# Weight streaming with five raw buffers and five high-part buffers instead of six and four

**Trace summary.** One profiled execution on the slowest core, in us unless ns is written; L12 is line 12 of the kernel. 1 busy time (PEld: TensorE's weight loads), 2 busy tenths in 40 slices (PEclk: granted clock), 3 DMA queues, 4 the chain that ended last, 5 costly groups with the idle time before them and its releaser, 6 DMA issues.

```text
span 1420.7 us, 16829 instructions; the slowest of 8 cores (1392.7 to 1420.7 us)
## 1 busy us (share of the span) xinstructions
PE 1266.7 (89%) x6798; PEld 931.8 (66%) x6798; DVE 1048.8 (74%) x1134; ACT 805.0 (57%) x824; POOL 24.0 (2%) x48
## 2 busy tenths in 40 slices
PE   6899999789999998997999999999499888887766
PEld 3576978577788797976997677677355545455333
DVE  4775885856667788777677786577679898888777
ACT  4554554664646456567545666556555656566665
POOL 2000000000000000000000000000000000000000
PEclk9999998998678698999999999999899899998999
DMA  9956756857667778597456989899999999999994
GB/s 295 340 210 227 251 215 207 267 208 237 213 235 246 229 227 280 181 325 250 178 215 192 341 282 342 272 296 340 334 342 342 340 342 343 340 329 336 347 330 193
DMA packets 56145, 391.43 MB, mean 276 GB/s; under 512 B 6592, under 2 KB 6766, under 8 KB 11100
## 3 DMA queue, kind: packets, MB, share of 16 engines
q1 hardware_dynamic: 52916, 377.36, 78.8%
q0 software_dynamic: 3152, 13.00, 2.7%
HBM read 385.46 MB, written 4.87 MB: 275 GB/s over the span
## 4 chain that ended last, share of the span: by engine, by line
PE 57%; DVE 16%; DMA 15%; ACT 7%; issue 4%; SPq 0%; DVEq 0%; ACTq 0%
DMA raw<-in_w_rest 11%; DVE wL L1583 10%; PE B L807 7%; PE B L804 7%; PE B L824 6%; PE B L825 5%; PE B L828 5%; ACT wH L1236 5%; DMA raw<-in_w_heads 4%; PE B L929 3%; PE B L951 3%; PE B L988 2%; PE B L1028 1%; PE B L905 1%; PE B L1069 1%
## 5 line engine op out<-in xcount | busy, mean ns | idle before, releaser
L1583 DVE TENSOR_TENSOR wL<-raw,wH 128x2048 fp32r<-128x2048 f32 (+1 forms) x340 | 766.2, 2277 | 173.0 <-ACT wH L1236 172.6
L1236 ACT ACTIVATE wH<-raw 128x2048 fp32r<-128x2048 f32 (+1 forms) x340 | 639.7, 1898 | 177.8 <-DMA raw<-in_w_rest 75.0
L807 PE MATMUL B<-wL,XA 128*84 128x512 f32 (+1 forms) x708 | 205.7, 415 | 22.1 <-DVE wL L1583 21.2
L804 PE MATMUL B<-wH,XA 128*84 128x512 f32 (+1 forms) x708 | 207.5, 417 | 19.2 <-ACT wH L1236 12.4
L807 PEld LDWEIGHTS B<-wL,XA 128*84 128x84 f32 x708 | 110.5, 161 | 93.8 <-DVE wL L1583 41.3
L804 PEld LDWEIGHTS B<-wH,XA 128*84 128x84 f32 x708 | 107.8, 162 | 75.7 <-issue 20.6
L824 PE MATMUL B<-hH,wH 128*128 128x264 f32 x384 | 105.4, 307 | 7.2 <-issue 7.2
L825 PE MATMUL B<-hL,wH 128*128 128x264 f32 x384 | 103.7, 303 | 0.0
L824 PEld LDWEIGHTS B<-hH,wH 128*128 128x128 f32 x384 | 80.8, 210 | 9.7 <-issue 8.7
L988 PEld LDWEIGHTS B<-stack,Z 84*128 84x128 f32 x444 | 62.8, 212 | 34.5 <-ACT Z L1236 20.6
L825 PEld LDWEIGHTS B<-hL,wH 128*128 128x128 f32 x384 | 81.0, 211 | 0.5
(11 more groups left out here) (297 smaller groups left out, 1560.4 us busy)
## 6 DMA issues: line engine op xcount, KB each, us to landing
raw<-in_w_rest SPq DMA_DIRECT2D x187, 1024.0 KB, 17.4
raw<-in_w_heads SPq DMA_DIRECT2D x160, 1024.0 KB, 7.2
raw<-in_w_rest SPq DMA_DIRECT2D x8, 768.0 KB, 21.2
xa<-in_xa SPq DMA_DIRECT2D x4, 528.0 KB, 10.7
gtok<-in_xtok POOLq DMA_DIRECT2D x1, 2048.0 KB, 13.8
s0g<-in_s_gla POOLq DMA_DIRECT2D x4, 512.0 KB, 6.8
out_gla_s<-s0g POOLq DMA_DIRECT2D x4, 512.0 KB, 3.9
mem<-in_mem POOLq DMA_DIRECT2D x1, 2048.0 KB, 16.0
```

What stands on the lines that cost most here:

```text
L804: pe.matmul(dst, X[:, q * QK + k, :], wh[:, k, :], start=(q == 0 and k == 0), stop=False)
L807: mm = pe.matmul(dst, X[:, q * QK + k, :], wl[:, k, :], start=False, stop=(st["last"] and k == QK - 1))
L1236: return act.activation(dst, src, ACT.Copy, scale=scale)
L1583: return dve.tensor_tensor(dst, x, y, op)
```

**Timings so far.**

- time, median of 3 runs: 1432.16 us (1420.32 to 1446.8)
- the profiled execution: its own time: 1422.56 us
- its span on the slowest core (core 6): 1420.7 us
- spans of the 8 cores: 1392.7 to 1420.7 us
- TensorE (PE) busy: 1266.7 us, 89%
- VectorE (DVE) busy: 1048.8 us, 74%
- ScalarE (ACT) busy: 805.0 us, 57%
- the hardware DMA queue (377.36 MB): 78.8% of 16 engines' span
- chain that ended last: PE 57%, DVE 16%, DMA 15%, ACT 7%, issue 4%

**Computes.**

```python
def hybrid_layer(x, mem_k, mem_v, s_gla, s_hgrn, conv_buf, lb, p):
    h = rmsnorm(x, p['norm_mix_g'])
    z = h @ p['w_in']                      # 2048 x 19472 (two token mixers, gates)
    ...                                    # GLA and HGRN2 linear attention
    o_mix = sigmoid(mix_a) * o_gla + sigmoid(mix_b) * o_hgrn
    x = x + o_mix @ p['w_out']             # 2048 x 2048
    mq = rmsnorm(x, p['norm_xattn_g']) @ p['w_mem_q']
    ...                                    # cross-attention; mem_k, mem_v = mem @ w_mem_k, mem @ w_mem_v
    x = x + mo @ p['w_mem_o']
    u = rmsnorm(x, p['norm_ffn_g']) @ p['w_ffn_up']   # 2048 x 11008
    ...                                    # causal convolution, silu(conv) * uv
    return x + act @ p['w_ffn_down']       # 5504 x 2048
```

**Patch.** The sixth raw buffer becomes a fifth high-part buffer; both are of 1 MB, so the memory taken is the same. ScalarE and VectorE now split chunk i + 4 at step i instead of chunk i + 3. The later additions of two and two raw buffers stay, so the counts become 5, 7 and 9 instead of 6, 8 and 10. Nothing else is edited; all indices follow from these constants.

```diff
-NRAW = 6
-NRAW_FFN = 10
+NRAW = 5
+NRAW_FFN = 9
 NCONST = 14
-NHIGH = 4
-LEAD = 3
+NHIGH = 5
+LEAD = 4
```

**Forecast.** TensorE was taken to bound the kernel to about 770 us, both TensorE and DMA to be high from 800 to 1000 us, then DMA full. Sum: 1432 + 12 + 15 - 3 = 1456 us, range 1428 to 1492.

**Effect.** Run time went up by 8.6%.

The changed kernel took 1546.44 us (median of 4 runs, 1534.11 to 1582.2), the kernel before 1426.24 us beside it. The ratio is 1.086, 95% interval 1.078 to 1.094. The profiled execution spans 1532.3 us on its slowest core, core 1; before it was 1420.7 us on core 6.

The account below looks back on a forecast made before the run.

Parts of the forecast that it names:

- Where the price would be paid: First stage, to about 770 us: chunk i+4 gets its buffer only after chunk i-1; ScalarE stands at landings, delaying its stage work.
- its 15 us of waits in the first stage: ScalarE's waits for DMA in the first stage before the change, 15 us, predicted to grow several times.
- the ring still turns: First stage: load to end of use takes about 16 us of a five-buffer ring's 24 us, so buffers still come round.
- the term of 12 us: First stage: TensorE stalls because ScalarE waits at landings and its stage work comes later, 12 us added.
- Fewer chunks in stock after 770 us, 15 us: From 770 us: each TensorE stall finds one chunk less, worth 3.1 us; about five such places, 15 us added.
- In the feed-forward stage nine buffers keep the queue full: Feed-forward stage: nine raw buffers still keep the DMA queue full; no time added for it.
- A gain of at most 10 us from the longer lead in the first stage: First stage: weight loads' waits for VectorE's wL are 6.7 us in all, so some 10 us at most to win.
- The other outcome that the prediction held possible: The fourth split chunk covers stage work that holds up splits, and buffers after 770 us suffice: 1422 us; no separate chance given.

**Why the prediction was wrong.**

**The main cause.** The changed kernel splits chunk i + 4 at step i, and with five raw buffers that chunk's load is issued only when TensorE has finished chunk i - 1. So one chunk, 4.8 us on average before the change, lies between the release of the buffer and the split, and a landing takes 6.7 us. ScalarE, which takes its work in order, stood at such landings 111 times, for 160 full loads of these weights, and its stage work, and VectorE's, came late to TensorE. ScalarE's waits for these loads went from 33.2 us to 290.2 us, and 95.7 of the 111.6 us between the two spans were lost before the first norm behind the token mixers, which ends the first stage. With only the lead put back to 3 the kernel took 1.025 of the time before instead of 1.086. With a sixth raw buffer added back and the lead left at 4 it took 1.029, against 1.092 for the same kernel with five; these two hold only half of the token rows, to make room. A load of a quarter of the bytes landed in 3.2 us, and with such loads the change cost 4.6% instead of 8.6%.

**Where the price would be paid: right.** The prediction named the mechanism: the buffer for chunk i + 4 is released two chunks later relative to its split, ScalarE stands at the landing and its stage work comes later, and its 15 us of waits in the first stage grow several times. They grew to 257.1 us, 17 times, which is far more than several.

**The size of it: wrong, and this is the step that failed.** The prediction put TensorE's stalls from this at 12 us for the stage, and argued that the ring still turns: about 16 us from load to end of use in a ring of 24 us. The 12 us themselves had no working. The argument asks whether a chunk arrives in time for its own matmuls; it leaves out that the split stands four chunks ahead of these matmuls, so that the landing has one chunk of 4.8 us and not the slack of the ring. For its own matmuls a chunk does arrive: TensorE's waits for low parts in the main blocks (L807) even fell, from 10.7 to 5.2 us up to the first norm on core 1. What did not arrive in time was the stage work behind the split, which TensorE needs much sooner than the chunk, and to which the prediction gave no price of its own: up to the first norm it waited 23.3 and 18.1 us for `AX`, a product input that VectorE finishes after its split (1.2 and 1.1 us before), and 11.3 us for `merge_v`, another piece of VectorE's stage work. With only the lead put back to 3 the waits for `AX` were 5.8 and 2.8 us up to the first norm; in the two kernels that hold half of the token rows they were 6.0 and 4.4 us with six raw buffers, 21.2 and 18.9 us with five. With the slower clock that came with these stalls (next point), the term of 12 us measured 96 us.

**TensorE's clock: left out.** On core 1, present in both traces, TensorE's busy time went from 1248.6 to 1295.8 us for the same 6798 matmuls, 47.2 us, at a mean granted clock of 0.894 instead of 0.931. Busy time times clock is the same within 0.4% (1162 and 1158 us), so the growth fits the slower clock. The span of that core grew by 132.1 us (1400.2 to 1532.3), so about a third of it is slower matmuls and two thirds (84.9 us) are TensorE idle. Nearly all of the added idle time came before the first norm: 919 - 785.6 = 133.4 us of idle time to 919 us, where the kernel before had 810 - 753.7 = 56.3 us to 810 us, some 10 us after its first norm on this core. The prediction counted only stalls, not what the stalls do to the clock.

**Fewer chunks in stock after 770 us, 15 us: right in size, mostly by luck.** From the first norm to the end the changed kernel took 613.3 us, before 597.4 us: 15.9 us more. But the kernel with the lead put back to 3 has the same raw buffers, one fewer than before at any time, and took 602.6 us there, only 5.2 us more. So the smaller stock of loads alone cost about a third of it; the rest came with the fourth chunk of lead. Which waits it was lost in, between the two norms above all (12.6 us), was not followed.

**In the feed-forward stage nine buffers keep the queue full: right.** From the second norm, which stands before this stage, to the end it took 404.0 us against 400.7 us, with the DMA engines at 0.99 of full from 1200 to 1300 us, though only at 0.93 from 1100 to 1200 us, at its start.

**A gain of at most 10 us from the longer lead in the first stage: right in its bound, without use.** Less waiting for split chunks could not pay for stage work that came later. The feed-forward stage shows this more clearly: there, on the slowest cores, TensorE's waits for split chunks in the main blocks (L804, L807) fell from 24.2 to 1.2 us, and its waits for `Z`, a copy out of PSUM that ScalarE makes behind its split, rose from 13.5 to 39.4 us. The prediction named neither. The other outcome that the prediction held possible, that a fourth split chunk would cover the hold-ups (1422 us), had the order reversed: the lead, bought with a raw buffer, created hold-ups.

The Trainium skill, page "DMA: Bandwidth & Descriptors", section on the anatomy of one DMA, says that the DMA engines do not wait on semaphores, and that the issuing sequencer waits before it dispatches. The trace agrees: a load whose buffer TensorE released at 460.04 us was issued by SyncE at 460.06 us, so nothing of its 5.97 us was hidden by queueing it earlier.

**What to carry to other kernels.**

When a buffer ring feeds an engine that works in order, count the chunks between the release of a buffer and the instruction that first waits for its new content, not only the depth of the ring: here, with a landing of 6.7 us and a chunk each 4.8 us, going from 3 to 2 cost 2.5 to 3%, and from 2 to 1 about 6% more. A lead that is one chunk longer and bought with a ring buffer shortens this distance by two. A shorter lead isn't free either: with the lead at 2 the distance was 3 again, and the kernel still took 1.040 of the time before, as TensorE then waited for split chunks in the feed-forward stage. And behind each wait placed in the stream of a busy engine, ask what small work stands there and who needs it next; average busy shares (ScalarE 57%) don't show it.

**What the runs showed of the hardware.**

**After a patchy stretch TensorE's clock fell to half.** Windows of the changed kernel, core 1, 3 us each: stretch, its length, busy us (and instructions) of PE, PEld, DVE, ACT and POOL, granted clock, share and GB/s of the DMA engines:

```profile
500.00:503.00 3.00, 3.00 (x14) 1.96 (x13) 2.69 (x4) 0.60 (x2) 0.00 (x0) 1.00 0.99 314
503.00:506.00 3.00, 2.02 (x9) 1.06 (x7) 2.11 (x2) 1.79 (x1) 0.00 (x0) 1.00 0.92 273
506.00:509.00 3.00, 1.39 (x6) 0.98 (x7) 2.31 (x5) 2.97 (x9) 0.00 (x0) 1.00 0.99 314
509.00:512.00 3.00, 2.52 (x11) 1.36 (x9) 1.63 (x2) 3.00 (x4) 0.00 (x0) 1.00 0.99 399
512.00:515.00 3.00, 1.09 (x10) 1.09 (x10) 3.00 (x4) 2.94 (x3) 0.00 (x0) 1.00 0.99 407
515.00:518.00 3.00, 3.00 (x18) 2.46 (x18) 2.97 (x5) 2.58 (x7) 0.00 (x0) 0.78 0.81 341
518.00:521.00 3.00, 3.00 (x6) 0.97 (x6) 3.00 (x3) 1.79 (x1) 0.00 (x0) 0.50 0.01 5
521.00:524.00 3.00, 3.00 (x12) 2.32 (x12) 3.00 (x4) 0.91 (x3) 0.00 (x0) 0.50 0.00 0
524.00:527.00 3.00, 3.00 (x9) 1.81 (x8) 2.90 (x11) 1.44 (x1) 0.53 (x1) 0.51 0.48 165
527.00:530.00 3.00, 3.00 (x14) 1.73 (x12) 2.36 (x2) 0.00 (x0) 0.00 (x0) 1.00 0.97 332
```

From 503 to 515 us TensorE was busy 7.0 of 12 us, in pieces. Then the granted clock fell to 0.50, its lower level of 1.2 GHz, and stayed there until about 527 us although TensorE was busy all the time. A change that adds stalls can thus cost more than the stalls last: on this core 84.9 us of added idle time came with 47.2 us of slower matmuls. The Trainium skill, page "TensorE: Matmul & The Clock Gate", in the section on what is actually happening, describes the lower level as the default that activity releases; the fall behind this patchy stretch agrees with it.

**A quarter of the bytes is half of the landing.** 256 KB landed in 3.2 us and 1024 KB in 6.7 us. These are the medians of the changed kernel with quarter loads and with full ones. That is 3.5 us for 768 KB, or 1.2 us for each 256 KB, and leaves an estimated 2.0 us that does not depend on size. The Trainium skill, page "DMA: Bandwidth & Descriptors", in the section on the anatomy of one DMA, fits a fixed 2.0 us plus the bytes at 436 GB/s to DMAs issued by GpSimd; these loads, issued by SyncE, agree with the fixed part. For the bytes they took an estimated 4.7 us for 1024 KB, which is some 225 GB/s, and here that measurement decides.
